# Gate and up weights of an expert as two whole 1 MB transfers instead of four half-size ones, in a mixture-of-experts decoder layer

## What was changed

Piece 0 becomes the whole gate weight and piece 1 the whole up weight, each one transfer of 1 MB whose rows per partition are 8 KB. Views `gu_hi` and `gu_lo` address gate and up together. Since every matmul of gate_up reads gate and up columns side by side, PE waits for both high parts before its first matmul and for both low parts before the first lo matmul, and raises `gu_used` by 2 at the end instead of by 1 after each half. ACT waits for 16 instead of 32 counts per load. The number and shape of matmuls and of conversions stay.

```diff
--- before.py
+++ after.py
@@ -323,6 +323,8 @@
         diag = w_raw[0][1].rearrange("p (i k t) -> p i k t", i=TT, t=P)
         w_lo = [pieces(ringp[:].rearrange("p s n -> p (s n)"), w_at[b]) for b in range(2)]
         w_hi = [pieces(arenap, 6144 * b) for b in range(2)]
+        gu_hi, gu_lo = ([t[:, at[b]:at[b] + 4096].rearrange("p (g j f) -> p g j f", g=2, j=8) for b in range(2)]
+                        for t, at in ((arenap, (0, 6144)), (ringp[:].rearrange("p s n -> p (s n)"), w_at)))
         re.at = 12288
         nfin = re.take(D)
         rx = Region(arena, 14336, 18432)
@@ -602,10 +604,8 @@
             def load_piece(e, b, k):
 
                 if k < 2:
-                    dst = w_raw[b][k].rearrange("p (g j f) -> p g j f", g=2, j=4)
-                    for g, w in enumerate(("exp_w_gate", "exp_w_up")):
-                        src = a[w][0][bass.ds(e, 1)].rearrange("e (p j) f -> (e p) j f", j=8)[:, 4 * k:4 * k + 4, :]
-                        sp.dma_start(dst[:, g, :, :], src).then_inc(sem(f"w_loaded{b}{k}"), 16)
+                    src = a[("exp_w_gate", "exp_w_up")[k]][0][bass.ds(e, 1)].rearrange("e (p j) f -> (e p) j f", j=8)
+                    sp.dma_start(w_raw[b][k].rearrange("p (j f) -> p j f", j=8), src).then_inc(sem(f"w_loaded{b}{k}"), 16)
                 else:
                     src = a["exp_w_down"][0][bass.ds(e, 1)].rearrange("e (p m) n -> (e p) m n", m=2)
                     sp.dma_start(w_raw[b][2].rearrange("p (m n) -> p m n", m=2), src).then_inc(sem(f"w_loaded{b}2"), 16)
@@ -1249,20 +1249,20 @@
             def gate_up(v, c):
 
                 out_gu = bank[2 + c][:, :].rearrange("p (g f) -> p g f", g=2)
+                pe.wait_ge(sem("gu_hi_ready"), 2 * v + 2)
                 for k in range(2):
-                    hi, lo = (w[c][k].rearrange("p (g j f) -> p g j f", g=2, j=4) for w in (w_hi, w_lo))
+                    hi, lo = gu_hi[c][:, :, 4 * k:4 * k + 4, :], gu_lo[c][:, :, 4 * k:4 * k + 4, :]
                     pe.wait_ge(sem("xe_hi_ready"), 2 * v + k + 1)
                     pe.wait_ge(sem("xe_lo_ready"), 2 * v + k + 1)
-                    pe.wait_ge(sem("gu_hi_ready"), 2 * v + k + 1)
                     for j in range(4):
                         for x_, t in enumerate((xe_hi, xe_lo)):
                             mm(out_gu, t[c][:, tile_cols(4 * k + j)], hi[:, :, j, :],
                                start=(k == 0 and j == 0 and x_ == 0), stop=False)
-                    pe.wait_ge(sem("gu_lo_ready"), 2 * v + k + 1)
+                    pe.wait_ge(sem("gu_lo_ready"), 2 * v + 2)
                     for j in range(4):
                         ins = mm(out_gu, xe_hi[c][:, tile_cols(4 * k + j)], lo[:, :, j, :], start=False,
                                  stop=(k == 1 and j == 3))
-                    ins.then_inc(sem("gu_used"), 1)
+                ins.then_inc(sem("gu_used"), 2)
 
             def act_turn(v, c):
 
@@ -1646,22 +1646,22 @@
                     A(ys[b][:, 512 * n:512 * n + 512], bank[4 + n][:, :], ACT.Copy).then_inc(sem("y_read"), 1)
 
             for k in range(2):
-                weights_hi(32, 0, k)
+                weights_hi(16, 0, k)
             act.wait_ge(sem("actS_ready"), 2)
             turned(0, 0)
-            weights_hi(32, 1, 0)
+            weights_hi(16, 1, 0)
             gated(0, 0)
             turned(1, 1)
-            weights_hi(32, 1, 1)
+            weights_hi(16, 1, 1)
             with act.Fori(0, more) as i:
                 for b in range(2):
                     c, u = 1 - b, 2 * i + b
                     act_turned(u, b)
                     weights_hi(16 * i + 16, b, 2)
-                    weights_hi(32 * i + 64, b, 0)
+                    weights_hi(16 * i + 32, b, 0)
                     gated(u + 1, c)
                     turned(u + 2, b)
-                    weights_hi(32 * i + 64, b, 1)
+                    weights_hi(16 * i + 32, b, 1)
                     store_y(u, b, 16 * i + 16)
             act_turned(2 * more, 0)
             weights_hi(16 * more + 16, 0, 2)
```

## The computation

```python
def block(inp):
    xb, gb = inp
    a = jnp.einsum('td,edf->tef', xb, w_gate)      # w_gate (64, 1024, 256)
    u = jnp.einsum('td,edf->tef', xb, w_up)        # w_up   (64, 1024, 256)
    return jnp.einsum('tef,efd->td', jax.nn.silu(a) * u * gb[..., None], w_down)
```

## Where the time went without the edit

| | before |
|---|---|
| median of 3 runs | 1472.4 us (1468.73 to 1476.77) |
| profiled execution, own time / span | 1484.35 us / 1482.5 us |
| PE busy | 1332.6 us (90%) |
| DVE busy | 1047.7 us (71%) |
| ACT busy | 778.7 us (53%) |
| mean granted PE clock | 0.945 of full |
| expert loop, 900 to 1400 us: mean DMA rate | 368 GB/s |
| expert loop, 1000 to 1100 us: PE / DVE / ACT busy | 98.20 / 88.53 / 83.90 us |

### One profiled run, no edit

How to read it: one execution, slowest core, us unless ns; L and a number is a source line. 1 busy time by engine, 2 the same in 40 slices (tenths; PEclk the granted TensorE clock), 3 DMA queues, 4 the chain that set the end, 5 groups by cost and what they waited for, 6 DMA issues and landing times.

```text
span 1482.5 us, 19386 instructions
## 1 busy us (share of the span) xinstructions
PE 1332.6 (90%) x6386; PEld 1021.6 (69%) x6386; DVE 1047.7 (71%) x1299; ACT 778.7 (53%) x952; POOL 430.8 (29%) x323
## 2 busy tenths in 40 slices
PE   4898888997898979998985999999999999999984
PEld 2686678564455457887953787887877888887841
DVE  1538584476798746344557798888888899998927
ACT  3613331442243543222221788888888888888811
POOL 1100010012221000000002365566665666665610
PEclk8897989899899989999998999999999999999997
DMA  8233312103115424234224899999999999999855
GB/s 296 81 111 118 114 36 79 43 15 107 48 53 170 143 79 135 86 99 143 69 95 143 292 382 403 393 381 368 369 369 363 363 345 364 351 365 359 314 219 227
DMA packets 126585, 314.57 MB, mean 212 GB/s; under 512 B 24197, under 2 KB 61386, under 8 KB 118090
## 3 DMA queue, kind: packets, MB, share of 16 engines
q1 hardware_dynamic: 108250, 288.73, 54.1%
q0 software_dynamic: 18288, 25.21, 4.7%
HBM read 316.49 MB, written 38.80 MB: 240 GB/s over the span
## 4 chain that ended last, share of the span: by engine, by line
PE 59%; DVE 15%; DMA 14%; ACT 5%; issue 4%; POOL 2%; SPq 1%; POOLq 0%; DVEq 0%; ACTq 0%
PE bank L893 14%; PE bank L1259 9%; PE bank L1287 7%; PE bank L898 7%; DMA arena<-h_dram,tok_of 5%; PE bank L1263 5%; DMA ring<-in_exp_w_up 5%; PE bank L1246 3%; DVE arena L2020 2%; DVE top L2019 2%; PE bank L1192 1%; DMA arena<-in_ada_w 1%; DMA ring<-in_w_in 1%; PE bank L963 1%; PE bank L1136 1%
## 5 line engine op out<-in xcount | busy, mean ns | idle before, releaser
L2264 DVE TENSOR_TENSOR ring_parts<-ring,arena_parts 128x2048 fp32r<-128x2048 f32 x186 | 423.0, 2289 | 61.3 <-ACT arena_parts L1619 60.4
L1619 ACT ACTIVATE arena_parts<-ring 128x2048 fp32r<-128x2048 f32 x186 | 355.9, 1929 | 52.6 <-DMA ring<-in_exp_w_up 48.8
L1259 PE MATMUL bank<-arena_parts,oTA_parts 128*128 128x512 f32 x496 | 199.9, 403 | 3.0 <-DVE oTC_parts L2279 1.5
L1259 PE MATMUL bank<-arena_parts,oTC_parts 128*128 128x512 f32 x496 | 194.6, 392 | 0.0
L1287 PE MATMUL bank<-arena_parts,oTB_parts 128*128 128x512 f32 x496 | 160.1, 404 | 5.1 <-DVE ring_parts L2264 5.1
L893 PE MATMUL bank<-hT_parts,ring_parts 128*128 128x512 f32 x344 | 146.8, 427 | 6.9 <-ACT arena L1542 3.7
L788 POOL DMA_INDIRECT y_dram<-arena,row_of x62 | 97.1, 1566 | 181.8 <-ACT arena L1646 178.6
L762 POOL DMA_INDIRECT arena<-h_dram,tok_of x63 | 132.5, 2103 | 56.3 <-POOL tok_of L774 52.7
L893 PE MATMUL bank<-x_parts,ring_parts 128*128 128x512 f32 x344 | 139.8, 406 | 0.0
L1263 PE MATMUL bank<-ring_parts,oTA_parts 128*128 128x512 f32 x496 | 134.0, 392 | 0.0
L1364 ACT ACTIVATE ring_parts<-ring 128x2048 fp32r<-128x2048 f32 (+1 forms) x38 | 64.7, 1709 | 104.5 <-DMA ring<-in_w_in 57.2
(11 more groups left out here) (416 smaller groups left out, 2233.2 us busy)
## 6 DMA issues: line engine op xcount, KB each, us to landing
ring<-in_exp_w_gate SPq DMA_DIRECT2D x124, 512.0 KB, 5.3
ring<-in_exp_w_up SPq DMA_DIRECT2D x124, 512.0 KB, 9.4
ring<-in_exp_w_down SPq DMA_DIRECT2D x62, 1024.0 KB, 9.7
ring<-in_w_in SPq DMA_DIRECT2D x25, 1024.0 KB, 5.4
ring<-in_ada_w SPq DMA_DIRECT2D x16, 1024.0 KB, 5.9
arena<-y_dram SPq DMA_DIRECT2D x8, 1536.0 KB, 9.7
arena<-in_ada_w SPq DMA_DIRECT2D x4, 2048.0 KB, 16.8
x<-in_x SPq DMA_DIRECT2D x2, 2048.0 KB, 12.5
```

The source lines that it names most:

```text
L1259: mm(out_gu, t[c][:, tile_cols(4 * k + j)], hi[:, :, j, :], start=(k == 0 and j == 0 and x_ == 0), stop=False)
L1619: A(w_hi[c][k], w_raw[c][k], ACT.Copy).then_inc(sem("gu_hi_ready" if k < 2 else "down_hi_ready"), 1)
L2264: v.tensor_tensor(w_lo[c][k], w_raw[c][k], w_hi[c][k].bitcast(F32), ALU.subtract).then_inc(sem("gu_lo_ready" if k < 2 else "down_lo_ready" ...
```

## Expected

The prediction took full DMA queues to bound the expert loop, PE close behind. Gain zero plus 12 us kept of a 33 us joint wait gave 1472 + 12 = 1484 us, range 1464 to 1508.

## Timing with the edit

Change in run time: +2.0%.

| | before | after |
|---|---|---|
| median | 1474.59 us (1468.73 to 1477.0) | 1509.18 us (1501.94 to 1525.26) |
| ratio after / before, 95% interval | | 1.0204 (1.0162 to 1.0245) |
| profiled execution, own time / span | 1484.35 / 1482.5 us | 1501.94 / 1500.1 us |
| loop, 900 to 1400 us: down weights loaded, so us per unit | 52, 9.62 | 49, 10.20 |
| loop, 1000 to 1100 us: PE / DVE / ACT busy | 98.20 / 88.53 / 83.90 us | 96.84 / 86.35 / 80.16 us |

The change made the kernel slower by 2.0%. The loop accounts for it: 10.20 - 9.62 = 0.58 us per unit, times 62 units 36 us, beside 34.6 us between the medians. These are counts of whole units in 500 us, so the 0.58 is rough.

A forecast was written before the change was run, and what follows sets the result against it.

The forecast's parts named there:

- DMA bounds the loop at 9.62 us per unit: Expert loop: full DMA queues set 500/52 = 9.62 us per unit; PE close behind at 9.39, slack 0.23 us.
- rows of 8 KB gain nothing: Weight loads in the expert loop: rows twice as long should give DMA little; gain put at zero.
- PE waits for the low part of the second piece: PE's start on low parts: 0.77 us too late, less slack 0.54 us per unit, 33 us over 62 units.
- The share that comes back: Part of the 33 us wait returned by the full queue; about a third kept, 0.2 us per unit, 12 us.
- the loads released 2.73 us later cost nothing: Weight loads leave half a product later; landings at 9.9 us exceed a unit, so queue stays full; no cost.
- it would end faster if 8 KB rows moved more bytes: Rival, expert loop: unit falls from 9.62 to PE's 9.39 us, 14 us gained, 1458 us; chance of faster 0.17.

## Looking back

### Why the direction was right and the size too small

The main cause of the measured slowdown, 1.0204 (1.0162 to 1.0245), is the late release: PE gives the gate and up buffers of a unit back together at the end of gate_up and no longer by halves, so that both loads start late and together. With this alone the kernel took 1.0208 of the time of before (1.0142 to 1.0274). In the changed kernel most of it reaches PE through the token gather: with each gather issued ahead of the scatter that it used to sit behind, some 7 us sooner after the turn, the change cost 0.8% instead of 2.0% (1.0077, against the kernel before with the same early gathers). The joint wait, in which PE waits for both low parts before its first low product, alone took 1.0079 (1.0047 to 1.0110). The parts do not add up: late release and joint wait together, with the old transfers, took 1.0243 (1.0170 to 1.0317), and 1.0208 times 1.0079 would be 1.029. Beside a late release the joint wait adds nothing that shows.

- **That DMA bounds the loop at 9.62 us per unit, with PE 0.23 us behind.** Right of the kernel before, but not complete. A third loop lay close and was not looked at: the gather lands, PE turns the rows and makes the down product, ACT stores y, GpSimd scatters it, copies the list and issues the gather of two units on. After the change one round of it took 20.07 and 20.26 us in two rounds read from the trace, 10.1 us per unit. The kernel before had the gather on its chain of waits too, with 9.94 us in one place. The share of the chain is no price, though: gathers held 5% of the span before and 14% after the change, but also 14% with the transfers alone changed, where the time stayed the same.
- **That rows of 8 KB gain nothing.** Right. With the transfers alone changed the ratio was 1.0024 (0.9988 to 1.0061). In the loop of the kernel before a 4 KB packet of weights took 175 ns on average and an 8 KB packet 350 ns; after, an 8 KB packet took 344 ns. The Trainium skill, "DMA: Bandwidth & Descriptors", section Specifications, puts the least size for line rate at 512 B; by that 4 KB rows had nothing to win, and the trace agrees.
- **That PE waits for the low part of the second piece, 33 us, of which 12 us are left after what is given back.** The mechanism was right: in the changed kernel PE waited 20.8 us for DVE in 49 units, 0.42 us each; with the joint wait alone it waited 0.53 us per unit at that place, and the time grew by 0.79% of 1474.59 us, 11.6 us. That 12 us was met is partly luck. The share that comes back, two thirds, was a guess from no row, and inside the whole change this term does not show on top of the late release.
- **That the loads released 2.73 us later cost nothing, and even give some back, since the queue stays full.** This step failed; alone it cost 2.1%, some 31 us. The queues went from 99.0% busy to 92.4%. The idle DMA was not the main price: with the change and early gathers they were 93.3% busy and the time was within 0.45% of before. In the changed kernel the larger part of the price was the gather. Those on the chain took 10.6 us on average against 9.2 us before, and the mean of all gathers rose from 8.2 to 9.8 us. Half of 1.4 us, 0.7 us per unit, is near the 0.50 to 0.58 us by which a unit got longer. Early gathers take away 1.0204 / 1.0077 = 1.0126, some 18 us, and that is a term that the sum lacked: 12 + 18 = 30 us, beside 34.6 us between the medians. This split is that of the changed kernel. With the late release alone the gathers got longer by 0.4 us only (mean of all), and loads of weights took as much more of the chain as gathers did (each 5.5 points), so there its way to PE is open.
- **That it would end faster if 8 KB rows moved more bytes.** The busy time per byte did fall a little (163.16 MB in 87.6% of 500 us are 373 GB/s, 155.11 MB in 81.6% are 380 GB/s), but by then DMA was not the limit.

The forecast was 1484 us, 12 us or 0.8% above the kernel before, where 2.0% was measured. The measured ratio times 1472.4 us is 1502 us, inside the range of 1464 to 1508; the median of the executions after, 1509.18 us, lies just outside. The direction came out right although the largest term was put at nothing.

What stays open is how the late release makes a gather land later. In the changed kernel the gather's issue (1086.79) and 2 MB of weight loads (1087.00 and 1087.52) fall together, and they share the engines: the Trainium skill, "DMA: Bandwidth & Descriptors", section Issuing engines are not separate DMA queues, says that transfers from different issuing engines interleave on the same 16 DMA engines. No run here moved the gather's issue against the burst alone, so that this is the reason was only argued. The shape of the transfers may have a part in it: the mean of all gathers was 8.8 us with the transfers alone changed and 8.9 us with the whole synchronization and the old transfers, against 9.8 us with both. Nor was the early gather run with the late release alone. The 0.8% that early gathers leave over equals the 0.8% of the joint wait alone, but that they are the same time was not shown: weights that land later would make PE wait for DVE too.

### What to carry to other kernels

When a release is moved later, follow not only the loads that wait for it but every other transfer that shares the DMA engines, and close each loop through the engines, divided by the number of units that it spans; a loop over two units with a 9 us latency in it can lie as close as the busiest engine. A full DMA queue does not mean that DMA is the only bound: here DMA stayed 7% idle and the change still cost only 0.8%, not 2.0%, once the gather was issued some 7 us earlier. Fewer, larger transfers were worth nothing here, where the rows were already 4 KB, and the coarser synchronization that comes with them is not free. Measure parts alone and together: costs that hide behind each other do not add.

### What the runs showed of the hardware

- Packets of 4 KB and 8 KB ran at the same rate in the full queue of the kernel before: 175 ns and 350 ns, both 23.4 bytes per ns and DMA engine. With the release late and the rows still 4 KB the two were no longer alike: 187 ns and 320 ns on average.
- In the changed kernel the transfers of weights landed sooner and the gathers later: by the landing counts in the traces a down weight took 8.4 us from issue to landing where it had taken 9.9 us, a gather 9.8 us where it had taken 8.0 us (medians, 900 to 1400 us).
- Moving waits is not moving time. With whole-matrix transfers alone PE waited 22.7 us for gathers in 500 us, against 9.7 us before, and the time changed by 0.24%, within noise; ACT had meanwhile lost its 38.7 us of waiting for weights.
- The two kernels with the whole synchronization took the same time (1.0243 with 4 KB rows, 1.0204 with 8 KB rows, intervals overlapping) by different waits: with 4 KB rows ACT waited 53.0 us for the up weights and PE 14.6 us for gathers, with 8 KB rows ACT 4.7 us for the gate weights and PE 26.9 us for gathers.
